# Two attentions on TensorE: the odd head's transposes move ahead of the preceding pair's value products

## The edit

The odd head's transposes are issued directly behind the even head's, and the value products of the preceding pair follow both. No instruction is added or left out, and the other engines' programs stay as they are.

```diff
                     if 1 <= n <= PAIRS:
                         probabilities(2 * n - 2)
+                        probabilities(2 * n - 1)
                     if n >= 2:
                         name = ("o", layer, n - 2)
                         bank = may_fill(pe, name)
...
                             mm = pe.matmul(bank[c * HD:(c + 1) * HD, P:T], v[:, 1, i * HD:(i + 1) * HD],
                                            prob_t[:, i % 4, T:3 * P], start=False, stop=True, skip_group_check=True)
                         mm.then_inc(full(name), 1)
-                    if 1 <= n <= PAIRS:
-                        probabilities(2 * n - 1)
```

## What the kernel has to compute

```python
for i in range(S // QBLOCK):                      # two blocks of 128 queries
    q0, kend = i * QBLOCK, (i + 1) * QBLOCK
    s = (einsum('bhqd,bhkd->bhqk', q_nope[:, q0:kend], k_nope[:, :kend])
         + einsum('bhqr,bkr->bhqk', q_rope[:, q0:kend], k_rope[:, :kend])) * scale
    p = softmax(where(mask, s, -inf))
    outs.append(einsum('bhqk,bkhd->bqhd', p, v[:, :kend]))
o = concatenate(outs, axis=1).reshape(B, S, WIDTH_A)
return (o * silu(gate)) @ w_o
```

## Where the time went without the edit

| | |
|---|---|
| median of three runs | 952.07 us |
| span of the profiled execution | 949.7 us |
| TensorE busy, whole span | 911.8 us (96%) |
| 712 to 766 us, attention of layer 0: TensorE, GpSimd busy | 53.34, 15.20 us of 54 |
| 886 to 936 us, attention of layer 1: TensorE, GpSimd busy | 49.84, 13.63 us of 50 |
| step 1, six transposes in a row, from their start to the next scores | layer 0: 721.65 to 722.36; layer 1: 885.79 to 886.54 |

### One profiled run, no edit

The page is one execution under the profiler, slowest core; times in us unless marked ns, Lnnn a source line. Parts: engine busy times, 40 slices in busy tenths (PEclk is TensorE's granted clock), DMA queues, the critical chain, the costliest instruction groups (busy, mean ns, idle before and its releaser), DMA issues.

```text
span 949.7 us, 13281 instructions
## 1 busy us (share of the span) xinstructions
PE 911.8 (96%) x5196; PEld 538.1 (57%) x5196; DVE 278.5 (29%) x734; ACT 208.2 (22%) x498; POOL 198.0 (21%) x329
## 2 busy tenths in 40 slices
PE   7999999999999999989899899999999999999996
PEld 5788686544443444434334344388766658688544
DVE  3399815311010111010000101144035446260334
ACT  3355614201110111101010011032215501011640
POOL 0288300121111111111011110032003202023221
PEclk9999999999999999999999999999999999999998
DMA  9997975879999999999999999992400943402001
GB/s 359 426 428 317 394 285 218 339 321 411 429 429 427 428 427 424 429 429 427 428 426 428 429 423 422 428 420 86 177 2 1 398 176 146 177 1 89 1 1 44
DMA packets 23962, 286.12 MB, mean 301 GB/s; under 512 B 2658, under 2 KB 3426, under 8 KB 5090
## 3 DMA queue, kind: packets, MB, share of 16 engines
q1 hardware_dynamic: 23184, 283.99, 72.2%
q10 hardware_dynamic: 722, 1.33, 0.4%
HBM read 284.26 MB, written 1.05 MB: 300 GB/s over the span
## 4 chain that ended last, share of the span: by engine, by line
PE 74%; DMA 16%; DVE 7%; ACT 1%; issue 1%; SPq 0%; POOL 0%; POOLq 0%; DVEq 0%; ACTq 0%
PE bank L1000 18%; PE bank L1247 18%; DMA arena<-in_w_expert_up 15%; PE bank L1264 8%; PE bank L1471 5%; DVE bank L1723 5%; PE bank L1274 4%; PE bank L1418 3%; PE bank L1450 2%; PE bank L1235 1%; PE bank L1484 1%; PE bank L1609 1%; PE bank L1053 1%; PE bank L1435 1%; PE bank L1496 1%
## 5 line engine op out<-in xcount | busy, mean ns | idle before, releaser
L1247 PE MATMUL bank<-arena 128*64 128x512 f32 x1024 | 228.0, 597 | 17.9 <-DMA arena<-in_w_expert_up 17.7
L1000 PE MATMUL bank<-arena 128*128 128x256 f32 (+1 forms) x992 | 211.1, 373 | 0.6 <-ACT arena L851 0.4
L1000 PEld LDWEIGHTS bank<-arena 128*128 128x128 f32 x992 | 183.2, 190 | 27.1 <-issue 3.4
L1247 PEld LDWEIGHTS bank<-arena 128*64 128x64 f32 x1024 | 78.1, 138 | 163.0 <-issue 162.3
L1264 PE MATMUL bank<-arena 128*64 128x512 f32 x512 | 116.9, 598 | 0.7 <-DVE arena L1916 0.6
L1920 DVE TENSOR_TENSOR arena<-bank,arena 64x512 f32<-64x512 f32 x32 | 21.8, 683 | 272.9 <-ACT arena L817 272.9
L821 ACT ACTIVATE arena<-bank 128x512 f32<-128x512 f32 x32 | 19.1, 597 | 377.0 <-PE bank L1256 377.0
L1264 PEld LDWEIGHTS bank<-arena 128*64 128x64 f32 x512 | 33.9, 136 | 66.7 <-issue 64.8
L577 POOL COPY der<-arena 128x4 f32 (+1 forms) x30 | 5.6, 187 | 313.7 <-PE bank L1256 294.3
L1274 PE MATMUL bank<-arena 64*128 64x256 f32 x512 | 65.8, 386 | 0.6 <-DVE arena L1938 0.5
L1723 DVE SCALAR_TENSOR_TENSOR bank<-arena,par,bank 128x256 f32<-128x256 f32 x143 | 58.3, 481 | 0.6
(11 more groups left out here) (259 smaller groups left out, 843.9 us busy)
## 6 DMA issues: line engine op xcount, KB each, us to landing
arena<-in_w_expert_down SPq DMA_DIRECT2D x32, 2048.0 KB, 29.8
arena<-in_w_expert_gate SPq DMA_DIRECT2D x26, 2048.0 KB, 26.0
arena<-in_w_expert_up SPq DMA_DIRECT2D x26, 2048.0 KB, 30.5
arena<-in_w_ada SPq DMA_DIRECT2D x12, 2048.0 KB, 32.0
arena<-in_w_expert_gate SPq DMA_DIRECT2D x12, 1024.0 KB, 19.9
arena<-in_w_expert_up SPq DMA_DIRECT2D x12, 1024.0 KB, 21.3
arena<-in_w_kv SPq DMA_DIRECT2D x4, 2048.0 KB, 15.7
arena<-in_w_in_b SPq DMA_DIRECT2D x4, 2048.0 KB, 8.2
```

What stands on the lines that cost most here:

```text
L1000: mm = pe.matmul(bank[part:part + m, at:at + n], w[:, k, lo:lo + m], rhs[:, k0 + k, :], start=(i == 0), stop=(i == tiles - 1))
L1247: mm = pe.matmul(GU_BANK[half * WIN:(half + 1) * WIN, :], xw[b][:, k, :], w[:, k, :], start=(k == 0), stop=(k == KD - 1), skip_group_check ...
```

## A guess before measuring

It took TensorE's queue to bound both attentions. Waits of 1.3 us (layer 0) and 1.45 us (layer 1), less 0.5 us of gains, made 2.25 us slower: 954.3 us, between 952.8 and 955.6, with 0.60 for slower.

## Timing with the edit

Change in run time: +0.3%.

The changed kernel takes 954.84 us (median of seven runs, 954.24 to 955.55); the kernel before took 952.07 us beside it (951.52 to 953.1). The ratio is 1.003, with a 95% interval from 1.0020 to 1.0039, so the change costs 2.8 us, between 1.9 and 3.7.

What follows compares the result with a forecast made beforehand.

Steps and rivals of the forecast that it cites:

- where TensorE is the bound: Both attentions: TensorE sets the time, busy for 53.3 of 54 us and 49.8 of 50 us.
- which steps wait: Odd head's transposes wait for GpSimd's scaling in layer 0 steps 3, 5, 7 and layer 1 steps 4 to 7.
- the size in layer 1: Layer 1, steps 4 to 7: next scores 0.32 us later, or 0.41 with the switch; 1.45 us in the sum.
- the size in layer 0: Layer 0: step 5 loses about 0.55 us, steps 3 and 7 lose 0.38 and 0.37; 1.3 us together.
- the gain of the other steps: Seven steps with both heads ready: six transposes in one group save 0.05 to 0.1 us each, about 0.5 together.
- The other side: GpSimd's recorded ends are late or the odd head is ready anyway; only 14 saved switches remain, time near 951.2 us.
- The sum of 2.25 us: Both attentions: layer 0 waits 1.3 us plus layer 1 waits 1.45 minus gains 0.5, slower by just above 0.2%.

## Looking back

### Why the prediction was right

**The main cause.** TensorE now waits for GpSimd's scaling of the odd head. Each attention works in steps of one pair of heads, and GpSimd finishes the odd head 0.80 us behind the even one (0.96 in layer 0, step 5), while three transposes of the even head take only about 0.33 us when others follow (six in a row took 0.75 us to the next group, three 0.42). In the old order the preceding pair's value products, 0.80 us from their start to the next group, stood in between and covered the difference. In the new order seven of the steps have an idle gap there, and those seven lengthen by 3.10 us together; all other steps change by -0.16 us. The kernel went from 952.07 to 954.84 us. Shown by runs: with the odd head's scaling cut to one column the new order took 951.42 us, with it delayed by 0.35 us 959.0 us; in the old order the same two edits gave 951.94 and 952.59 us, beside 952.38 us without them. So neither the order alone nor GpSimd's load alone costs this time, only the two together.

**Right: where TensorE is the bound.** The prediction said that TensorE's own queue sets the time in both attentions, and that a wait there reaches the end. The attentions grew by 2.94 us and the span by 3.1.

**Right: which steps wait.** It named steps 3, 5 and 7 of layer 0 and 4 to 7 of layer 1, from the recorded end of the odd head's scaling and the start of the even head's transposes in the trace of before. These seven and no others show the gap, and step 4 of layer 0, where the odd scaling ended 0.20 us behind the even transposes' start, shows none.

**Right: the size in layer 1.** It worked out 0.32 us for a step, or 0.41 if TensorE still pays 0.1 us for its switch to the scores; the four steps measured 0.32, 0.31, 0.32 and 0.42 us. The switch is not paid again in this layer: the second half of the value products gave way to the scores after 0.32 us (903.20 to 903.52), as it had to the odd head's transposes before (900.82 to 901.14). The 0.42 is step 7, which had no such switch to lose: output products, not scores, follow there, and they had come 0.38 us behind the odd transposes' start where scores came after 0.48. The sum took 1.45 us for the four, and they measured 1.37.

**Too small: the size in layer 0.** It gave 0.38, 0.55 and 0.37 us for steps 3, 5 and 7; they measured 0.52, 0.69 and 0.52, so each term was 0.14 or 0.15 short. Of this, 0.10 or 0.11 lies at the start of the step. The first scores, which now follow value products and no longer transposes, took 0.55 us to the next ones where they had taken 0.45; before and after, step 3:

```profile
728.16 0.61 PE L1493 MATMUL bank<-arena 96*128 96x128 f32 x4
728.61 1.03 PE L1496 MATMUL bank<-arena 96*128 96x256 f32 x4
```

```profile
728.26 0.71 PE L1493 MATMUL bank<-arena 96*128 96x128 f32 x4
728.81 1.03 PE L1496 MATMUL bank<-arena 96*128 96x256 f32 x4
```

The prediction allowed for a switch to the scores only in layer 1. The other 0.03 to 0.04 us come from its reading of the transposes: its terms for steps 3 and 7 come out with 0.42 us for three of them, but transposes that had waited took 0.45, the figure it used in layer 1. With that figure the three terms would be 0.41, 0.57 and 0.40.

**Too large: the gain of the other steps.** It gave about -0.5 us for the seven steps that find both heads ready. They measured -0.37, and step 9 of both layers, left out of the sum, lost 0.10 and 0.11, so that -0.16 is left. In layer 1, steps 2 and 3 gained 0.15 us each. In layer 0 the group of six saved only 0.02 to 0.07 us in a step, and the scores behind value products, 0.1 us longer, took that back. In steps 8 and 9 of both layers the output products do the same; before and after, layer 0, step 8:

```profile
752.48 3.60 PE L1471 MATMUL bank<-arena 128*128 128x512 f32 x8
```

```profile
754.21 3.70 PE L1471 MATMUL bank<-arena 128*128 128x512 f32 x8
```

Step 6 of layer 0 alone gained 0.18 us there, by something else: from its products ahead of the output products to its transposes it took 2.41 us before (743.82 to 746.23) and 2.16 after (745.31 to 747.47). The three traces in the old order all show 2.41, the three in the new order all 2.16; what holds TensorE up there was not tested. Without these 0.25 us the nine steps would have lost about 0.1 us together instead of gaining 0.16.

That the 0.1 us is a change of tile shape was not isolated. The Trainium skill, in "TensorEngine Tiling (Array Packing)", section "Key Properties", says that changing the tiling mode drains TensorE. The rows would fit that: the value products load 128x64 weights and their neighbours 128-wide ones, and in layer 1, where the scores use 64 rows, the new order saves one change in a step, in layer 0 none.

**The other side, refuted and confirmed.** The prediction's way to a time near 951.2 us was that GpSimd's recorded ends come later than its data, or that the odd head is ready anyway. The first does not hold: in all seven gaps the transposes start 0.14 or 0.15 us behind the recorded end of the scaling. The Trainium skill, in "Perfetto Trace Analysis", section "GPSIMD Engine Instruction", calls such spans unreliable; for this instruction the traces show ends that can be used. The second half is what the run with the short scaling made true, and it measured 951.42 us. The time came near 951.2 in another way than the prediction had it, though: not by 0.05 to 0.1 us in each of 14 steps, but by 0.67 us in layer 1 alone, while layer 0 gained nothing (+0.05).

The sum of 2.25 us was low by 0.7 against the traces (2.94), by about 0.5 against the clock (2.77): the layer 0 waits were 0.43 us too small together, the gains 0.34 us too large, and the layer 1 waits 0.08 us too large. That the miss was not larger is in part luck, by the 0.25 us of step 6 that the prediction did not foresee.

### What to carry to other kernels

Work that stands between two dependent groups on a busy engine may be cover for another engine's latency: before grouping like with like, compare the producer's spacing between its outputs (0.80 us here) with the consumer's time for one of them (0.33 us). If the producer is slower, the work in between belongs there, and the switch that a group would save (0.02 to 0.15 us in a step here) is the smaller price, against 0.31 to 0.69 us for a step that waits. A table of ready times against start times, step by step, from the old trace was enough to name the steps that would wait.

### What the runs showed of the hardware

Behind value products of 64 columns, the scores of layer 0 and the output products of both layers took about 0.1 us longer than behind transposes (0.55 for 0.45 us; 3.70 for 3.60 us). The scores of layer 1 did not: they took 0.32 or 0.33 us to the next ones in either order (903.52 to 903.84 after, 901.62 to 901.95 before). Transposes that waited for GpSimd started 0.14 or 0.15 us behind the recorded end of its scaling. GpSimd needed 0.27 us for one column (0.43 once), and 0.37 us, or 0.35 from start to start, for 128 columns in this kernel, so 127 columns fewer saved only 0.10 us.
